# A two-layer transformer kernel in split fp32: the beginning of the second mixer reordered, some of its vector work given to GpSimd

**Trace summary.** One profiled execution on the slowest core, in us unless ns is written; L12 is line 12 of the kernel. 1 busy time (PEld: TensorE's weight loads), 2 busy tenths in 40 slices (PEclk: granted clock), 3 DMA queues, 4 the chain that ended last, 5 costly groups with the idle time before them and its releaser, 6 DMA issues.

```text
span 1285.0 us, 22880 instructions
## 1 busy us (share of the span) xinstructions
PE 1204.6 (94%) x8638; PEld 1085.1 (84%) x8638; DVE 807.0 (63%) x1600; ACT 587.8 (46%) x1074; POOL 82.0 (6%) x91
## 2 busy tenths in 40 slices
PE   5989999989998998999999999999999989999996
PEld 5988899988998998988899888788777779888786
DVE  4765645657977755566565545566666667675773
ACT  4764443454222343433333444555555446555543
POOL 1320000002231000000000000000000000002000
PEclk9999999999998999999999998999999989889998
DMA  7544444433323452467886671121111124323210
GB/s 273 179 152 147 133 164 148 148 115 116 121 94 115 138 195 76 150 257 281 294 289 216 235 272 65 66 68 66 64 50 66 49 70 161 115 67 99 67 34 33
DMA packets 48061, 175.04 MB, mean 136 GB/s; under 512 B 5392, under 2 KB 5520, under 8 KB 47568
## 3 DMA queue, kind: packets, MB, share of 16 engines
q1 hardware_dynamic: 47088, 168.92, 38.9%
q0 software_dynamic: 864, 4.65, 1.0%
HBM read 172.50 MB, written 1.05 MB: 135 GB/s over the span
## 4 chain that ended last, share of the span: by engine, by line
PE 42%; issue 9%; DVE 4%; ACT 2%; POOL 0%; POOLq 0%; ACTq 0%; DVEq 0%
PE lin L1231 9%; PE lin L1233 9%; PE lin L1232 9%; PE score L1371 2%; PE o_bank L1393 2%; PE lin L1251 1%; PE lin L1252 1%; PE lin L1253 1%; PE score L1303 1%; PE sum_bank L1334 1%; PE sum_bank L1345 1%; PE lin L1287 1%; PE pt_bank L1303 1%; PE lin L1289 1%; PE lin L1288 1%
## 5 line engine op out<-in xcount | busy, mean ns | idle before, releaser
L1741 DVE TENSOR_TENSOR w_lo<-w_raw,w_hi 128x1024 fp32r<-128x1024 f32 (+1 forms) x272 | 330.9, 1223 | 206.7 <-ACT w_hi L1529 163.7
L1529 ACT CAST w_hi<-w_raw 128x1024 fp32r<-128x1024 f32 (+1 forms) x272 | 274.9, 1035 | 80.0 <-PE lin L1233 49.2
L1231 PE MATMUL lin<-XH,w_hi 128*128 128x256 f32 x448 | 129.7, 290 | 14.1 <-DVE w_lo L1741 14.1
L1232 PE MATMUL lin<-XL,w_hi 128*128 128x256 f32 x448 | 127.5, 285 | 0.0
L1233 PE MATMUL lin<-XH,w_lo 128*128 128x256 f32 x448 | 127.5, 284 | 0.0
L1231 PE MATMUL lin<-NH,w_hi 128*128 128x256 f32 x416 | 120.4, 290 | 1.6 <-DVE NL L1893 1.6
L1232 PE MATMUL lin<-NL,w_hi 128*128 128x256 f32 x416 | 117.6, 283 | 0.0
L1233 PE MATMUL lin<-NH,w_lo 128*128 128x256 f32 x416 | 117.5, 283 | 0.0
L1231 PEld LDWEIGHTS lin<-XH,w_hi 128*128 128x128 f32 x448 | 86.7, 193 | 16.8 <-ACT w_hi L1529 13.4
L1670 ACT ACTIVATE probs<-score,stat 128x512 f32<-128x512 f32 (+1 forms) x88 | 53.0, 606 | 103.9 <-DVE stat L2019 78.9
L1231 PEld LDWEIGHTS lin<-NH,w_hi 128*128 128x128 f32 x416 | 79.6, 191 | 14.6 <-issue 12.6
(11 more groups left out here) (378 smaller groups left out, 3173.6 us busy)
## 6 DMA issues: line engine op xcount, KB each, us to landing
w_raw<-in_ada SPq DMA_DIRECT2D x48, 512.0 KB, 5.5
w_raw<-in_w_out SPq DMA_DIRECT2D x32, 512.0 KB, 3.3
w_raw<-in_gate SPq DMA_DIRECT2D x22, 512.0 KB, 6.1
w_raw<-in_up SPq DMA_DIRECT2D x22, 512.0 KB, 3.7
w_raw<-in_ffn_out SPq DMA_DIRECT2D x16, 512.0 KB, 3.8
w_raw<-in_q SPq DMA_DIRECT2D x16, 512.0 KB, 3.7
w_raw<-in_z SPq DMA_DIRECT2D x16, 512.0 KB, 3.3
w_raw<-in_k SPq DMA_DIRECT2D x10, 512.0 KB, 3.4
```

The lines of the kernel that those rows point to most:

```text
L1231: nc.tensor.matmul(bank[:, 0:W], wh, moving(H, kk), start=first, stop=False)
L1232: nc.tensor.matmul(bank[:, 0:W], wh, moving(L, kk), start=False, stop=False)
L1529: scal.copy(w_hi[:, i % HL, 0:n], raw[:, tile["i"] % RAW, 0:n]).then_inc(w_hi_ready, 1)
L1741: vec.tensor_sub(w_lo[:, i % HL, 0:n], raw[:, tile["i"] % RAW, 0:n], w_hi[:, i % HL, 0:n].bitcast(F32)).then_inc(w_lo_ready, 1)
```

**Starting point.**

- time, median of 2 runs: 1288.13 us (1285.7 to 1290.56)
- the profiled execution: 1286.79 us, span 1285.0 us
- PE busy: 1204.6 us (94%), 8638 matmuls
- DVE busy: 807.0 us (63%)
- ACT busy: 587.8 us (46%)
- POOL busy: 82.0 us (6%), 91 instructions
- mean granted TensorE clock: 0.976
- DMA: 175.04 MB, mean 136 GB/s

**Task.**

```python
def gqa_mixer(h, hc, w_in, w_out, qk_g, cos, sin, with_ctx_out):
    def project(t):
        p = t @ w_in
        q, k, v, z = jnp.split(p, [GQ_Q_WIDTH, GQ_Q_WIDTH + GQ_KV_WIDTH, GQ_Q_WIDTH + 2 * GQ_KV_WIDTH], axis=-1)
        q = rms_norm(q.reshape(B, L, GQ_HEADS, GQ_HEAD_DIM), qk_g[0])
        k = rms_norm(k.reshape(B, L, GQ_KV_HEADS, GQ_HEAD_DIM), qk_g[1])
...
    q = apply_rope(q, cos, sin)
    k = apply_rope(k, cos, sin)
    k_all = jnp.concatenate([k, kc], axis=1)
    v_all = jnp.concatenate([v, vc], axis=1)
...
    for i in range(DEPTH_2):
...
        h = rms_norm(x, pre_g[i]) * (1.0 + scale) + shift
        hc = rms_norm(xc, pre_g[i]) * (1.0 + cscale) + cshift
...
        x = x + gate * rms_norm(y, post_g[i])
        if not last:
            xc = xc + cgate * rms_norm(yc, post_g[i])
```

**Change tried.** Query tiles 0 to 2 are computed side by side: `side_by_side` waits for the split weights of all three and then runs feature tile by feature tile over the three. The two key tiles are done in the same way. The second half of each residual step of layer 0 (the addition) goes from VectorE to GpSimd, and so do the three operations of the rotation of each query tile, with semaphores of their own. Stream 0's additions, its sum and its `norm_q` stand one tile sooner in `beside`. Stream 1's additions come as two groups of four after query tiles 3 and 4, its `norm_q` after tile 6 as before. The means of the keys stand behind the key tiles, after the last query rotation and the query norms' power.

```diff
-        def beside(i, st):
+        def beside(i):
 
             if i == 0:
-                rt_step(NY[st])
-            elif i == 1:
-                bc_step(NY[st])
-            elif i < 5:
-                for k in range(3 * (i - 2), min(DT, 3 * (i - 1))):
-                    add_y(st, k)
+                rt_step(NY[0])
+            elif i < 4:
+                if i == 1:
+                    bc_step(NY[0])
+                for k in range(3 * (i - 1), min(DT, 3 * i)):
+                    add_y(0, k)
+            elif i == 4:
+                rt_step(NQ[0])
             elif i == 5:
-                rt_step(NQ[st])
-            elif i == 6:
-                norm_q(st)
+                norm_q(0)
 
         for t in range(8):
             out_half(0, t)
...
         out_pos = n_split[0]
         for t in range(8):
             out_half(1, t)
-            beside(t, 0)
+            beside(t)
         g_out.append(n_lin[0] - 1)
         W3x = operand(W3H, W3L, False, ops3[0])
         q_norms = [new_norm(P, T) for _ in range(GQ_HEADS)]
         for t, N in enumerate(q_norms):
             N["bank"], N["col"] = pt_bank, 4 * t
         k_norms = [new_norm(P, 2 * T) for _ in range(GQ_KV)]
-        late, roped_3 = None, []
-
-        def finish(late):
-            if late is None:
-                return
-            steps.append(("sqmm", late["sq"]))
-            if late["t"] is not None:
-                rope_step(QB[:, late["t"], :], 64, tab2[:, 2, :], tab2[:, 3, :], late["g"])
-            else:
-                rt_step(late["N"])
+        q_sums, roped_3 = [], []
+
+        def q_turn(t):
+
+            sums, g = q_sums[t]
+            steps.append(("sqmm", sums))
+            rope_step(QB[:, t, :], 64, tab2[:, 2, :], tab2[:, 3, :], g, None, True)
+
+        def beside_q(i):
+
+            if i == 2:
+                own_sums()
+                rt_step(NY[1])
+                q_turn(0)
+            elif i == 3:
+                bc_step(NY[1])
+                q_turn(1)
+                for k in range(4):
+                    add_y(1, k)
+            elif i == 4:
+                own_sums()
+                for k in range(4, DT):
+                    add_y(1, k)
+                q_turn(2)
+                q_turn(3)
+            elif i == 5:
+                own_sums()
+                rt_step(NQ[1])
+                q_turn(4)
+            elif i == 6:
+                norm_q(1)
+                q_turn(5)
+            elif i == 7:
+                q_turn(6)
 
         for t in range(8):
             lin_step("q_3", t, DT, True, W3x, T, ("qk3", QB, ("qk_g", 0), q_norms[t]))
-            finish(late)
-            late = {"sq": lin_sq[0], "g": n_lin[0] - 1, "t": t}
-            own_sums()
-            beside(t, 1)
-        W3 = operand(W3H, W3L, True, ops3[1])
+            q_sums.append((lin_sq[0], n_lin[0] - 1))
+            if t == 2:
+                together("q_3", range(3))
+            beside_q(t)
+        W3, k_sums = operand(W3H, W3L, True, ops3[1]), []
         for t in range(GQ_KV):
             lin_step("k_3", t, DT, True, W3, 2 * T, ("qk3", KB, ("qk_g", 1), k_norms[t]))
-            finish(late)
-            if t == 0:
-                steps.append(("rt", {"N": q_norms[-1], "n": q_norms[0]["n"], "tts": T // P, "many": GQ_HEADS}))
-            late = {"sq": lin_sq[0], "N": k_norms[t], "t": None}
+            k_sums.append(lin_sq[0])
+        together("k_3", range(GQ_KV))
+        q_turn(7)
+        steps.append(("rt", {"N": q_norms[-1], "n": q_norms[0]["n"], "tts": T // P, "many": GQ_HEADS}))
+
+        def k_mean(t):
+            steps.append(("sqmm", k_sums[t]))
+            rt_step(k_norms[t])
+
+        k_mean(0)
 
...
         for part in range(2):
             lin_step("v_3", 0, DT, False, W3, 2 * T, ("tok", VB, 0, None), "split", part)
             if part == 0:
-                finish(late)
+                k_mean(1)
...
+                elif kind == "q_rope":
+                    eng.wait_ge(q_roped, n)
...
+                    pe.wait_ge(q_roped, u["query"] + 1)
...
+                if kind == "rope" and s["pool"]:
+                    r = rot[:, s["slot"] % 2, 0:T]
+                    pool.wait_ge(rot_ready, s["r"] + 1)
+                    pool.wait_ge(tab_in, 16)
+                    nc.gpsimd.tensor_tensor(s["dst"], s["dst"], s["cos"], ALU.mult)
+                    turned[0] += 1
+                    nc.gpsimd.tensor_tensor(r, r, s["sin"], ALU.mult).then_inc(pool_chain, 1)
+                    pool.wait_ge(pool_chain, turned[0])
+                    nc.gpsimd.tensor_tensor(s["dst"], s["dst"], r, ALU.add).then_inc(q_roped, 1)
+                if kind == "post" and not s["layer"]:
+                    pool.wait_ge(y_normed, s["y_n"])
+                    nc.gpsimd.tensor_tensor(s["res"][:, s["k"], :], s["res"][:, s["k"], :], probs[:, 2 + s["k"] % 2, 0:T],
+                                            ALU.add).then_inc(res_ready, 1)
...
+                if not s["layer"]:
+                    if k >= 2:
+                        dve.wait_ge(res_ready, s["res_n"] - 2)
+                    vec.scalar_tensor_tensor(u, s["y"], coef[:, 1, k:k + 1], r, ALU.mult, ALU.mult).then_inc(y_normed, 1)
+                    return
                 chain(vec.scalar_tensor_tensor(u, s["y"], coef[:, 1, k:k + 1], r, ALU.mult, ALU.mult))
                 vec.tensor_add(s["res"][:, k, :], s["res"][:, k, :], u).then_inc(res_ready, 1)
...
             def rope(s):
+                if s["pool"]:
+                    return
```

More of the change, by code:

```diff
@@ L188, in program @@
         hg_dec, hg_k = sem("hg_dec"), sem("hg_k")
-        rot_ready, rot_half, roped = sem("rot_ready"), sem("rot_half"), sem("roped")
+        rot_ready, rot_half, roped, q_roped = sem("rot_ready"), sem("rot_half"), sem("roped"), sem("q_roped")
+        y_normed, pool_chain = sem("y_normed"), sem("pool_chain")
         scored, maxed, exped, probs_ready = (sem(n) for n in ("scored", "maxed", "exped", "probs_ready"))
@@ L355, in post_step @@
             n_res[0] += 1
+            n_y[0] += not layer
             steps.append(("post", {"N": N, "layer": layer, "st": st, "y": y, "res": res, "k": k, "g": g,
-                                   "res_n": n_res[0]}))
+                                   "res_n": n_res[0], "y_n": n_y[0]}))
             return n_res[0]
@@ L366, in program, with rope_step @@
         groups = []
-        n_rope = [0]
-        def rope_step(dst, halves, cos, sin, after_g=None, after_res=None):
-            steps.append(("rope", {"r": n_rope[0], "dst": dst, "half": halves, "cos": cos, "sin": sin,
+        n_rope, n_roped, n_q_roped, n_y = [0], [0], [0], [0]
+        def rope_step(dst, halves, cos, sin, after_g=None, after_res=None, pool=False):
+            steps.append(("rope", {"r": n_rope[0], "dst": dst, "half": halves, "cos": cos, "sin": sin, "pool": pool,
                                    "after_g": after_g, "after_res": after_res, "slot": len(rot_uses)}))
             n_rope[0] += 1
-            rot_uses.append(("rope", n_rope[0]))
+            done = n_q_roped if pool else n_roped
+            done[0] += 1
+            rot_uses.append(("q_rope" if pool else "rope", done[0]))
         ada_at = [0]
@@ L966, in k_ready @@
             rope_step(KB[:, t, 0:T], 64, tab2[:, 2, :], tab2[:, 3, :], None, n_res[0])
-            roped_3.append(n_rope[0])
+            roped_3.append(n_roped[0])
         for part in range(2):
@@ L979, in head_gq @@
             for part in range(2):
-                u = {"segs": [(0, 512, None)], "scale": GQ_HD ** -0.5, "need_g": stage_last["v_3"], "need_key": kv_,
+                u = {"segs": [(0, 512, None)], "scale": GQ_HD ** -0.5, "need_g": stage_last["v_3"], "need_key": kv_, "query": h,
                      "rt": rt[:, q_norms[h]["n"], part:part + 1],
@@ L1446, in _ @@
         def _(pool):
+            turned = [0]
             nc.gpsimd.memset(mhalf[:, :], -0.5).then_inc(pool_const, 1)
```

**Effect.** Slower: a run takes 2.0% more time than it did.

The changed kernel takes 1312.32 us (median of 2 runs, 1310.79 to 1313.86) against 1288.13 us: a ratio of 1.0199, 95% interval 1.0170 to 1.0229, so 24 us slower. The interval lies on both sides of 2%.

The account below looks back on a forecast made before the run. From the first query tile to attention, operands, splits and the clock were taken to bound the kernel, not TensorE. Terms 1 - 4 + 6 + 2 = 5, less about 2, gave 3 us slower: 1291 us, range 1276 to 1303.

Parts of the forecast that it names:

- Splits behind the shift: At both groups: the next weight splits stand behind the shift; queries ready near 1111, TensorE idle from 1103.
- Queries, 1 us lost: First shift to query tile 2: shift some 4 us sooner, but tile 2 ends at 1120 to 1123, was 1120.6; 1 lost.
- Between the groups, 4 us won: Query tile 2 to second shift: about 23 us where it was 27 us, so 4 us won.
- Keys, 6 us lost: Key tiles after the second shift: both run after 10 us of waiting, 11.5 us where 5.7 remained; 6 us lost.
- Behind the keys, 2 us: After the key tiles: last rotation, queries' power and keys' power in series on GpSimd hold the keys' norm about 2 us.
- Relief of VectorE, 2 us won: Moving 16 additions and 24 rotation operations off VectorE wins about 2 us.
- The size of a GpSimd operation: Each moved 128x256 operation on GpSimd takes about 0.7 us, from half of 1.3 us for 128x512.
- The slow end: Whole kernel: GpSimd operations of twice the size and a lower clock in both idle stretches give 1315 us; chance 0.03.
- The fast end: Whole kernel: splits slip ahead of the shifts, 15 us won, 1273 us; faster by over 2% had chance 0.04.

**Why the prediction was wrong.**

It named the mechanism and mis-sized what it costs: 1291 us with a range of 1276 to 1303, against 1312.32 us. The step that failed most is the stretch between the two groups (query tiles 0 to 2, and the two key tiles), where it counted 4 us won and 6.3 us were lost, since it left out TensorE's own waits and the half clock there. The main cause of the measured 24 us is the side-by-side order of the tiles: with it alone undone the changed kernel took 1298.87 us, 13.4 us less, and with it alone put into the kernel before the time rose from 1288.79 to 1305.27 us. The rest is the new order of the steps (some 6 us: 1294.46 us with side by side and GpSimd both undone) and the additions and rotations on GpSimd (4.4 us more, 1298.87 us, with tiles one after the other).

- **Splits behind the shift: right.** The prediction said that a group could start only after splits that ScalarE and VectorE take after the shift, TensorE idle until then. The first key matmul waited 8.91 us for a low part. With those splits taken ahead of the shift, in the kernel before with both groups, the keys were done 13.0 us after the second shift began; it had been 23.2 us, and 15.7 us with the tiles one after the other. 6 to 8 us of the time came back.
- **Queries, 1 us lost: too small.** First shift to the end of query tile 2 took 24.7 us instead of 19.0, and the shift came 1.0 us sooner, not 4, so 4.6 us were lost. The way from the beginning of the shift to the group had its size, 13.5 us where 13 were counted. What failed is the worth of the earlier shift. With nothing but the new order of the steps (1294.46 us) the first shift came 2.6 us nearer to VectorE's read of the first sum of stream 0 (22.8 us instead of 25.4), but TensorE then waited 4.1 us, ahead of the first query tile, for the square of an output tile that ScalarE takes only behind the earlier shift; the changed kernel has the same 4.1 us, and the sum has nothing for it. The changed kernel also gave some 1.5 us of the 2.6 back to a stretch at 0.50 among the output tiles. That stretch is in the trace with all vector work on VectorE too (1307.52 us) and not in that of the order alone, which does the same steps up to there, so no part of the change is shown to cause it. The group ran at half clock until 1121.7, but the kernel before had as much of that in this stretch (6.6 us, after 6.7): the loss here is idle time, 7.2 us instead of 1.9.
- **Between the groups, 4 us won: this is the step that failed most.** 6.3 us were lost, a miss of 10 us out of 21. The sum put the second shift 23 us after query tile 2; it came 33.9 us after it (before: 27.6). It counted the queues of the vector engines and left TensorE out: TensorE was idle for 5.5 us instead of 1.7, and ran at half clock for 16.7 us instead of 10.1, half of which is lost. A group frees its slots only at its end, so the next split came then: TensorE waited 2.9 us for VectorE's read of a sum that stood behind it, where it waited 0.5 us with the tiles one after the other. Later it waited 2.2 us for the squares of additions that GpSimd had yet to do; with the additions on VectorE that was still 1.5 us, and there too four of them stand in one piece. The clock fell to half behind both waits. The same stretch took 30.3 us with the tiles one after the other, 33.0 us with all vector work on VectorE, and 27.1 us with both undone.
- **Keys, 6 us lost: nearly right.** 8.6 us. The group began 11.2 us after the shift where 10 were counted, and TensorE was idle for 8.9 us. The group's first four microseconds at 0.50 were not in the sum, though the clock was named for the queries.
- **Behind the keys, 2 us: too small.** 4.3 us. The wait that was foretold is there, 2.1 us for GpSimd's power; the 3.4 us at half clock behind it are not in the sum. The tail grows without GpSimd too: with nothing but the new order it is 22.5 us instead of 15.6 (TensorE waits 3.7 us for the query sums to be read, and then the clock is 0.50), and with nothing but side by side in the kernel before it is 22.1 us. With the rotations on GpSimd and the tiles one after the other it is 19.5 us.
- **Relief of VectorE, 2 us won: none seen.** VectorE was busy 11.4 us less, but it was busy for only 41% of this part. What TensorE waited for longest was work that stayed where it was: the shifts and the splits and squares behind them. With the tiles one after the other the move to GpSimd cost 4.4 us.
- **The size of a GpSimd operation was right**, 0.7 us where nothing disturbed it, and 0.8 to 1.3 us on average. The slow end, 1315 us with a chance of 0.03, asked for twice that size and for the lower clock in both idle stretches. The clock did fall in both; the size was not it, for the move to GpSimd costs 4 to 5 us only. Whether the change is over 2% slower, the runs leave open (1.0199, 1.0170 to 1.0229).
- **The fast end**, 15 us won if splits slip ahead of the shifts, was tried in part: the kernel before with both groups and the splits ahead took 1297.22 us, still 0.8% slower than before.

The terms were taken as independent sums of one engine's queue. Over all the stretches TensorE was idle 18.9 us longer and ran at half clock 17.5 us longer, of which about half is lost; the sum held the lower clock for the query group only, where the kernel before had as much of it.

Left open: a version with four banks for the query group, and one with the query sums read ahead of the keys, were not tried, nor one that keeps the first shift where it was. How the growth of the tail, 4 to 8 us in the kernels that have it, divides between the wait and the clock is argued from the traces, not isolated by a run.

**What to carry to other kernels.**

Computing several tiles side by side makes one start condition of several: all their weights and all their output banks. Before doing it, list what each engine has in its queue ahead of the last of these; if that is the producer of the operand, the overlap it was meant to use is lost. The same list is due when a producer is moved forward: what stood ahead of it, here the square of an output tile, now comes behind it. A chain that crosses TensorE should be costed with the clock: the traces show half-speed stretches behind waits of some microseconds. Compare them with those that the kernel already had; only the difference counts.

**What the runs showed of the hardware.**

- After a wait, TensorE's granted clock fell to 0.50 (1.2 GHz) and stayed there for some 3 to 10 us, also over matmuls that followed without a gap. In the kernel after:

```profile
1142.00:1144.00 2.00, 1.67 (x9) 1.50 (x8) 0.55 (x2) 0.88 (x3) 1.59 (x2) 0.55 0.00 0
1144.00:1146.00 2.00, 2.00 (x11) 2.00 (x11) 0.71 (x1) 1.20 (x2) 0.00 (x0) 0.50 0.00 0
...
1150.00:1152.00 2.00, 2.00 (x11) 2.00 (x11) 0.00 (x0) 1.66 (x5) 0.62 (x2) 0.50 0.00 0
1152.00:1154.00 2.00, 2.00 (x19) 2.00 (x18) 0.14 (x1) 1.96 (x5) 1.92 (x3) 0.89 0.00 0
```

 TensorE had done little just before (0.31 us busy between 1140 and 1142). 11 matmuls in 2 us where there are 19 at full clock. It fell once more at about 1155.8 us, for some 3 us, with no wait ahead of it: TensorE had been busy since 1143.6 without a gap, between 1152.3 and 1154.5 with 20 matmuls of two columns. Why it fell there is open.

- A GpSimd operation of 128x256 took 0.72 us, but 1.59 us when a VectorE subtraction of 128x1024 had begun just ahead of it, and that subtraction took 1.41 to 1.43 us where it takes 1.23 us alone. Timeline of the kernel after, POOL, and DVE:

```profile
1133.71 0.74 POOL L1518 TENSOR_TENSOR rot<-rot,tab 128x256 f32<-128x256 f32 x1
1134.53 1.59 POOL L1520 TENSOR_TENSOR QB<-QB,rot 128x256 f32<-128x256 f32 x1
...
1139.78 0.72 POOL L1520 TENSOR_TENSOR QB<-QB,rot 128x256 f32<-128x256 f32 x1
```

```profile
1129.11 1.23 DVE L1792 TENSOR_TENSOR w_lo<-w_raw,w_hi 128x1024 fp32r<-128x1024 f32 x1 [12.21 <-ACT w_hi L1580]
...
1134.10 1.43 DVE L1792 TENSOR_TENSOR w_lo<-w_raw,w_hi 128x1024 fp32r<-128x1024 f32 x1 [3.69 <-issue]
```

 The GpSimd operation ends 0.59 us after the VectorE one, nearly its own length, as if it had waited for it; and the VectorE one had begun while the GpSimd operation ahead still ran (until 1134.45). The Trainium skill says so too (SBUF — State Buffer, "SBUF: two separate sides"): GpSimd and a VectorE instruction with two SBUF inputs take turns at a shared pair of ports, a whole instruction at a time. The trace agrees for the GpSimd operation. The VectorE one was only 0.20 us longer, though it had begun 0.35 us before the GpSimd operation ahead ended.
